# Part of the modulation products moved from ahead of the first mixer into its head loop

### What does this kernel compute?

```python
mod_l = jnp.split((jax.nn.silu(c) @ ada_w[layer] + ada_b[layer])[:, None, :], 6, axis=-1)
mod_c = jnp.split(jax.nn.silu(c_ctx) @ ada_w[layer] + ada_b[layer], 6, axis=-1)
h_lat = _modulate(xl, mod_l[0], mod_l[1])
h_ctx = _modulate(xc, mod_c[0], mod_c[1])
y_lat, y_ctx = _conformer_mlstm_mixer(h_lat, h_ctx, ...)
xl = xl + mod_l[2] * y_lat
xl = xl + mod_l[5] * _conv_ffn(_modulate(xl, mod_l[3], mod_l[4]), ...)
```

### What was edited?

- Only 4 chunks of layer 0 stand ahead of the mixer (`ada_first`). The 8 others and the 12 of layer 1 form one list of 20, done in the head loop in turns of 2 and 3, alternately in banks 7, 4 and 7; bank 4 also holds the turn's scores. Their rows go to `h` instead of `ada_rows`, copied by ScalarE.
- The start's table is cut in two: the columns needed at once are loaded first, then three weight slots, then `x`; the rest of the table follows after slot 8.
- VectorE begins the convolution taps between the weight remainders of units 10 to 19 (5 taps after a remainder, or one piece of the gate computation and 2 taps), 10 more after them, and 5 at each of 16 places in the loop (8 before).
- The squares of the heads are summed by ScalarE inside the loop; after it, transposes of the heads stand ahead of the variance, and the heads take `h[0:4]`, the convolution `h[4:8]` (the rows of the output weight are exchanged to match), with the input halves of the heads made before those of the convolution.

```diff
 PLAN = [
-    ("ada0", 24), ("ab_gates", 1), ("ab", 10), ("ada1", 24), ("ab_out", 4),
+    ("ada_first", 8), ("ab_gates", 1), ("ab", 10), ("ada_later", 40), ("ab_out", 4),
...
+    LATER = 2 * ADA_CHUNKS - FIRST
+    COUNTS = [2, 3] * HEADS_M
+    STARTS = [sum(COUNTS[:i]) for i in range(2 * HEADS_M + 1)]
+    def ada_product(pe, bank):
+        for half in range(2):
             w = pe.slots.take().rearrange("p (k c) -> p k c", k=4)
             for k in range(4):
-                mm = nc.tensor.matmul(ps[0:2, ada_row_bank(layer, chunk), :], silu_c[:, 4 * half + k, :], w[:, k, :],
+                mm = nc.tensor.matmul(ps[0:2, bank, :], silu_c[:, 4 * half + k, :], w[:, k, :],
                                       start=(half == 0 and k == 0), stop=(half == 1 and k == 3))
             mm.then_inc(slot_read, 1)
...
+    def ada_row_out(act, n, bank, row):
+        nc.scalar.activation(h[0:2, 4 + n % 4, :], ps[0:2, bank, :], ACT.Copy).then_inc(row, 1)
...
+    def later_product(pe, n, i):
+        j = n - STARTS[i]
+        if j == 1:
+            pe.eng.wait_ge(sem("m_decay_ready"), i + 1)
+        elif n == 0:
+            pe.eng.wait_ge(sem("mods0_ready"), 1)
+        elif j == 2:
+            pe.eng.wait_ge(sem("ada_later_row"), n - 1)
+        else:
+            pe.eng.wait_ge(sem("ada_later_row"), n if COUNTS[i - 1] == 3 else n - 1)
+        ada_product(pe, (7, 4, 7)[j])
...
+    def ada_first(norm_products, norm_squares, norm_scaling):
         def tensor(pe):
-            for chunk in range(ADA_CHUNKS):
-                if chunk == ADA_CHUNKS // 2:
+            pe.eng.wait_ge(sem("silu_c_ready"), 1)
+            for n in range(FIRST):
+                if n == FIRST // 2:
                     norm_products(pe)
-                ada_products(pe, 0, 2 * chunk, 2)
-                if chunk:
-                    ada_turns(pe, 0, chunk - 1, 1)
-            ada_turns(pe, 0, ADA_CHUNKS - 1, 1)
+                if n >= 2:
+                    pe.eng.wait_ge(sem("ada_first_row"), n - 1)
+                ada_product(pe, n % 2)
+                if n:
+                    turn(pe, n - 1)
+            turn(pe, FIRST - 1)
...
                 if i:
                     eng.wait_ge(sem("m_decay_ready"), i)
+                    eng.wait_ge(sem("ada_later_row"), STARTS[i - 1] + 2)
                 mm = nc.tensor.matmul(ps[:, 4, :], ident[rr, 64 * d + hd:64 * d + hd + 1].to_broadcast([HEADS_M, P]),
                                       neg[rr, :], start=True, stop=True)
                 mm.then_inc(sem("m_scores_done"), 1)
-                ada_products(pe, 1, 3 * i, 3)
+                for n in range(STARTS[i], STARTS[i + 1]):
+                    later_product(pe, n, i)
                 eng.wait_ge(sem("m_weights_ready"), i + 1)
                 if i:
                     eng.wait_ge(sem("m_h_taken"), i)
-                ada_turns(pe, 1, 3 * i // 2, 3 * (i + 1) // 2 - 3 * i // 2)
+                while turned < STARTS[i + 1] - 1:
+                    later_turn(pe, turned)
+                    turned += 1
...
+            pieces = [None, log_gates, gate_sums, gate_rows, gate_maxima, gate_ends]
+            for g in range(8 + C.buffers, 20):
                 C.rest(dve, g)
...
+                piece = pieces.pop(0) if pieces else None
+                if piece:
+                    piece()
+                taps(2 if piece else 5)
+            taps(10)
+            each = -(-len(order) // (4 * HEADS_M))
             for i in range(2 * HEADS_M):
...
-                taps(3 + 4 * i, 5 + 4 * i)
+                taps(each)
                 eng.wait_ge(sem("m_decay_ready"), i + 1)
...
-                taps(5 + 4 * i, 7 + 4 * i)
+                taps(each)
                 eng.wait_ge(sem("m_h_done"), i + 1)
...
         @block.sync
         def _(sp):
-            sp.dma_start(tab[:, :], table[:, 0:NRES]).then_inc(table_ready, 16)
+            sp.dma_start(tab[:, 0:NFIRST], table[:, 0:NFIRST]).then_inc(sem("table_first"), 16)
+            for s in range(NS):
+                sp.dma_start(ring[:, s, :], stream[s]).then_inc(weights_ready[s], 16)
+            sp.dma_start(x[:, :, :], x_in).then_inc(x_ready, 16)
             sp.dma_start(arena[:, ARENA - NTAB + NRES:ARENA], table[:, NRES:NTAB]).then_inc(sem("start_masks_in"), 16)
-            sp.dma_start(ring[:, 0, :], stream[0]).then_inc(weights_ready[0], 16)
-            sp.dma_start(x[:, :, :], x_in).then_inc(x_ready, 16)
-            for s in range(1, NS):
-                sp.dma_start(ring[:, s, :], stream[s]).then_inc(weights_ready[s], 16)
-            with sp.Fori(1, used // NS) as r:
+            for n in range(NS, 3 * NS):
+                sp.wait_ge(slot_read, n + 1 - NS)
+                sp.dma_start(ring[:, n % NS, :], stream[n]).then_inc(weights_ready[n % NS], 16)
+            sp.dma_start(tab[:, NFIRST:NRES], table[:, NFIRST:NRES]).then_inc(table_ready, 16)
+            with sp.Fori(3, used // NS) as r:
```

The end of the mixer on VectorE, ahead of the output projection:

```diff
-            N.wait(eng, "mean", 1)
-            eng.wait_ge(sem("m_ss_ready"), 1)
-            for b in range(4):
-                nc.vector.tensor_tensor(u[:, b, :], u[:, b, :], ps[:, 7, :], ALU.subtract)\
-                  .then_inc(N["centred"], 1)
             eng.wait_ge(sem("m_rms_ready"), 1)
             dve.add(nc.vector.reciprocal(small[:, 0:16], small[:, 16:32]))
             dve.settle()
...
-            cuts["ab_out"].rest(dve, 0)
+            N.wait(eng, "mean", 1)
+            for b in range(4):
+                nc.vector.tensor_tensor(u[:, b, :], u[:, b, :], ps[:, 7, :], ALU.subtract)\
+                  .then_inc(N["centred"], 1)
+            for hd in range(HEADS_M):
+                eng.wait_ge(sem("m_hT_done"), hd + 1)
+                nc.vector.scalar_tensor_tensor(h[:, hd, :], ps[:, hd, :], col("head_gain")[:, hd:hd + 1],
+                                               sig_o[:, hd, :], ALU.mult, ALU.mult).then_inc(sem("mix0_cat_h"), 1)
             N.wait(eng, "std", 1)
             dve.add(nc.vector.reciprocal(lfs, gi))
             dve.settle()
             N.wait(eng, "square", 4)
             for b in range(4):
                 nc.vector.tensor_tensor(u[:, b, :], u[:, b, :], lfs, ALU.mult).then_inc(N["scaled"], 1)
+            cuts["ab_out"].rest(dve, 0)
             for hd in range(HEADS_M):
-                eng.wait_ge(sem("m_hT_done"), hd + 1)
-                nc.vector.scalar_tensor_tensor(h[:, 4 + hd, :], ps[:, hd, :], col("head_gain")[:, hd:hd + 1],
-                                               sig_o[:, hd, :], ALU.mult, ALU.mult).then_inc(sem("mix0_cat_h"), 1)
+                cuts["ab_out"].input_rest(dve, hd, h[:, hd, :])
```

More of the change, by code:

```diff
@@ L350, in tensor @@
         def tensor(pe):
-            pe.eng.wait_ge(table_ready, 16)
+            pe.eng.wait_ge(sem("table_first"), 16)
         return dict(name="start", scalar=scalar, vector=vector, tensor=tensor)
[L358 to L376, removed]
+    LATER = 2 * ADA_CHUNKS - FIRST
@@ L380, in ada_products @@
                                       start=(half == 0 and k == 0), stop=(half == 1 and k == 3))
             mm.then_inc(slot_read, 1)
-    def ada_turns(pe, layer, first, count):
-        for chunk in range(first, first + count):
-            pe.eng.wait_ge(sem(f"ada{layer}_row"), chunk + 1)
-            if chunk:
[L389 to L410, removed]
-        dve.settle()
-        v = mods[:, layer, :, :].rearrange("p (a b) s -> p a b s", a=2)[:, :, 8:16, :]
-        nc.vector.tensor_scalar(v, v, 1.0, None, ALU.add).then_inc(sem(f"mods{layer}_ready"), 1)
@@ L416, in ada0, with ada_turn, first_row_out @@
-    def ada0(norm_products, norm_scaling):
+    def ada_turn(pe, n, cols, turned):
+        for j in range(4):
+            mm = nc.tensor.transpose(cols[:, 2 * j:2 * j + 2], h[0:2, 4 + n % 4, j * P:(j + 1) * P], ident[0:2, 0:2])
+        mm.then_inc(turned, 1)
+    def ada_row_out(act, n, bank, row):
+        nc.scalar.activation(h[0:2, 4 + n % 4, :], ps[0:2, bank, :], ACT.Copy).then_inc(row, 1)
+    def first_row_out(act, n):
+        slots_read(act.eng, "ada_first", 2 * (n + 1))
+        ada_row_out(act, n, n % 2, sem("ada_first_row"))
@@ new lines, in later_columns @@
+    def later_columns(n):
+        layer, chunk = divmod(n + FIRST, ADA_CHUNKS)
+        at = 400 + 8 * (chunk if layer else n)
+        return ps[:, 5 if layer else 6, at:at + 8]
+    def later_product(pe, n, i):
[9 more added lines that the diff above has]
+        ada_product(pe, (7, 4, 7)[j])
@@ new lines, in later_turn, with later_row_out, ada_vectors @@
+    def later_turn(pe, n):
+        pe.eng.wait_ge(sem("ada_later_row"), n + 1)
+        ada_turn(pe, n, later_columns(n), sem("ada_later_turned"))
+    def later_row_out(act, n, i):
+        slots_read(act.eng, "ada_later", 2 * (n + 1))
+        if n >= 4:
+            act.eng.wait_ge(sem("ada_later_turned"), n - 3)
+        ada_row_out(act, n, (7, 4, 7)[n - STARTS[i]], sem("ada_later_row"))
+    def ada_vectors(dve, layer, lo, hi, cols):
```

(133 more changed lines are left out.)

95 lines of the change are left out of this document (42 added, 53 removed).

### What did one profiled run look like?

One profiled execution on the slowest core, in us unless ns is written; L12 is line 12 of the kernel. 1 busy time (PEld: TensorE's weight loads), 2 busy tenths in 40 slices (PEclk: granted clock), 3 DMA queues, 4 the chain that ended last, 5 costly groups with the idle time before them and its releaser, 6 DMA issues.

```text
span 2947.3 us, 39038 instructions
## 1 busy us (share of the span) xinstructions
PE 2780.8 (94%) x14244; PEld 2195.6 (74%) x14244; DVE 1919.4 (65%) x2496; ACT 1508.2 (51%) x2157; POOL 17.8 (1%) x19
## 2 busy tenths in 40 slices
PE   8899978999989889998999999899999999999997
PEld 1374346888764489986999876788888888888886
DVE  0335854555224857656555456498988989889896
ACT  1222134323224544435544435387877878778785
POOL 0000000000000000000000100000000000000000
PEclk9999989999999999999999998899999999999999
DMA  7523521222222034432355430288988989889893
GB/s 284 201 86 114 187 99 71 101 91 95 94 78 97 19 123 168 181 129 72 143 186 184 139 125 26 86 331 352 358 345 336 374 343 368 340 341 370 337 374 144
DMA packets 80499, 581.51 MB, mean 197 GB/s; under 512 B 8832, under 2 KB 9984, under 8 KB 9984
## 3 DMA queue, kind: packets, MB, share of 16 engines
q1 hardware_dynamic: 80384, 579.90, 52.4%
HBM read 578.82 MB, written 1.05 MB: 197 GB/s over the span
## 4 chain that ended last, share of the span: by engine, by line
PE 87%; DVE 8%; ACT 3%; issue 1%; DMA 1%; SPq 0%; ACTq 0%; DVEq 0%
PE ps L2309 7%; PE ps L2307 7%; PE ps L2308 7%; PE ps L274 7%; PE ps L276 7%; PE ps L275 7%; PE ps L379 5%; PE ps L2334 3%; PE ps L2336 3%; PE ps L2335 3%; PE ps L966 3%; PE ps L967 3%; PE ps L965 3%; DVE parts L249 2%; PE ps L293 1%; PE ps L294 1%
## 5 line engine op out<-in xcount | busy, mean ns | idle before, releaser
L249 DVE TENSOR_TENSOR parts<-ring,parts 128x1024 fp32r<-128x1024 f32 x294 | 357.7, 1224 | 458.0 <-ACT parts L240 443.5
L240 ACT ACTIVATE parts<-ring 128x1024 fp32r<-128x1024 f32 x294 | 307.7, 1054 | 464.7 <-PE ps L276 208.7
L274 PE MATMUL ps<-parts 128*128 128x256 f32 (+1 forms) x1472 | 476.7, 324 | 7.2 <-DVE arena L1040 5.3
L275 PE MATMUL ps<-parts 128*128 128x256 f32 (+1 forms) x1472 | 469.9, 319 | 0.0
L276 PE MATMUL ps<-parts 128*128 128x256 f32 (+1 forms) x1472 | 469.7, 319 | 0.0
L2518 DVE TENSOR_TENSOR parts<-ring,parts 128x1024 fp32r<-128x1024 f32 x280 | 334.3, 1221 | 15.6 <-ACT parts L2372 1.6
L2372 ACT ACTIVATE parts<-ring 128x1024 fp32r<-128x1024 f32 x280 | 292.1, 1060 | 67.5 <-PE ps L2309 60.5
L274 PEld LDWEIGHTS ps<-parts 128*128 128x128 f32 x1472 | 280.6, 191 | 32.6 <-DVE arena L1040 9.4
L2307 PE MATMUL ps<-parts 128*128 128x512 f32 x752 | 298.3, 397 | 0.0
L275 PEld LDWEIGHTS ps<-parts 128*128 128x128 f32 x1472 | 280.6, 191 | 21.0 <-issue 1.2
L276 PEld LDWEIGHTS ps<-parts 128*128 128x128 f32 x1472 | 280.7, 191 | 19.7
(11 more groups left out here) (398 smaller groups left out, 4783.7 us busy)
## 6 DMA issues: line engine op xcount, KB each, us to landing
ring<-in_stream_dram SPq DMA_DIRECT2D x380, 1024.0 KB, 4.8
h<-in_stream_dram SPq DMA_DIRECT2D x112, 1024.0 KB, 5.0
arena<-in_stream_dram SPq DMA_DIRECT2D x56, 1024.0 KB, 4.9
x<-in_x_dram SPq DMA_DIRECT2D x1, 2048.0 KB, 14.4
tab<-in_table_dram SPq DMA_DIRECT2D x1, 1909.0 KB, 7.3
out_dram<-x SPq DMA_DIRECT2D x1, 1024.0 KB, 4.8
arena<-in_table_dram SPq DMA_DIRECT2D x1, 144.0 KB, 7.8
```

The lines of the kernel that those rows point to most:

```text
L240: nc.scalar.activation(self.w_lead[:, self.buffer(g)], units(ring[:, n % NS, :])[:, g % UPS], ACT.Copy)\
L249: nc.vector.tensor_tensor(self.w_rest[:, self.buffer(g)], units(ring[:, n % NS, :])[:, g % UPS], self.w_lead[:, self.buffer(g)].bitcast(F3 ...
L274: nc.tensor.matmul(dst, wl[:, k, :], xl, start=(k == 0), stop=False)
L275: nc.tensor.matmul(dst, wl[:, k, :], xr, start=False, stop=False)
```

### How long did it take before?

| what | value |
|---|---|
| median of 3 runs | 2946.73 us (2946.72 to 2948.15) |
| profiled execution, its own time | 2949.15 us |
| its span in the profile | 2947.3 us |
| mean granted clock of TensorE | 0.971 |
| TensorE matmuls busy | 2780.8 us (94%) |
| VectorE busy | 1919.4 us (65%) |
| ScalarE busy | 1508.2 us (51%) |
| first modulation of `h` begins | 111.20 us |
| matmuls of TensorE from 118 to 190 us (projections) | 290 records, busy 71.39 us |
| head loop begins (scores of the first head) | 249.62 us |
| first product of the output projection | 417.49 us |

### What was expected?

TensorE was taken to set the pace until 111 us and to be full in the loop, so only removed idle time counts: -5 - 8 - 5 - 4 = -22, so 2925 us, between 2913 and 2939.

### Faster or slower?

Run time went down by 1.2%.

| | before | after |
|---|---|---|
| median | 2946.72 us (2940.37 to 2948.15, 4 runs) | 2908.82 us (2908.11 to 2909.98, 4 runs) |
| ratio to the kernel before | | 0.9876, 95% interval 0.9859 to 0.9893 |
| profiled execution, and its span | 2949.15 us, 2947.3 us | 2909.98 us, 2908.1 us |
| mean granted clock of TensorE | 0.971 | 0.977 |

The change takes 37.9 us away, 1.2 to 1.3%. The runs of the kernel before spread over 10 us, those of the kernel after over 2 us, and the profiled execution of before lies at the upper end of its spread; so of the 39.2 us between the two spans a few belong to the execution that was profiled. Thirteen later runs of the kernel before had a median of 2943.39 us; against those the gain is 34.6 us.

The account below looks back on a forecast made before the run.

Parts of the forecast that it names:

- That moving the chunks is worth nothing: Start and head loop: 8 x 7.29 = 58 us leave the start and 58 us arrive in the loop.
- Start, forecast -5: Start: second weight slot usable from about 11.5 us instead of 19.02; fourth queues behind the input, taking some 3 us back.
- Projections, forecast -8: Projections: gate scans spread out remove TensorE's 4.6 us wait for a remainder, and about 3 us of lost clock.
- The clock part: Projections: about 3 us more gained from clock lost after the gap of 4.6 us.
- the danger: Projections: taps outlast a projection unit, ten remainders each come about 3 us late at lowered clock; about 2955 us.
- Loop, forecast -5: Head loop: two banks alternate for the products, so most of TensorE's 5.8 us wait for evicted modulation rows goes.
- That fewer taps in the loop free nothing: Head loop: fewer taps there free an engine that was not the limit; no gain counted.
- End of the mixer, forecast -4: End of the mixer: head squares and first four input pieces done earlier; 7.8 us wait for first remainders about halves.

### Why was the prediction right or wrong?

Forecast was a gain of 22 us to 2925 us, between 2913 and 2939; measured were 37.9 us and 2908.8 us. Each of the four stages got shorter, as forecast, but by more than forecast, and for the start and the end of the mixer not by the path that was given: the sum missed by 16 us, and the largest part of that is in the head loop. Between the two profiles, less 58.3 us for the eight chunks, the four stages gave 5.9, 10.2, 14.0 and 7.0 us; each part put back alone cost its own stage 6.5, 10.6, 11.8 and 7.5 us; forecast were 5, 8, 5 and 4.

**Main cause of the outcome.** TensorE sets the pace in the projections and in the head loop; in the start it waits for the first weights, and at the end of the mixer for a chain of VectorE and ScalarE. Four rearrangements took away times in which it stood still or ran at the lower clock. Put back one at a time, they cost 10.6 us (VectorE's order in the projections), 12.4 us (the second bank in the loop), 9.2 us (the order of the first transfers) and 8.8 us (the order at the end of the mixer). All put back together, with only the move of the eight chunks left, the kernel took 2944.9 us against 2943.4 us for the kernel before run beside it, a ratio of 1.000 (0.999 to 1.001).

**That moving the chunks is worth nothing** was the first claim, and it held, by that last kernel.

**Start, forecast -5.** Measured -5.9 between the traces, and 6.5 with the old order of transfers put back. The forecast was that the second weight slot is used at 11.5 us instead of 19.02 us (7.5 us) and that the fourth, queued behind the input, takes about 3 us back. The second slot was used at 12.82 us (6.2 us earlier), because TensorE was on the first slot until then, from 6.42 to 12.81 us; and the fourth took only 0.5 us back, because TensorE still had work from the three slots before it. Both terms missed, in opposite directions, so the nearness of 5 to 5.9 is partly luck. Nor did TensorE set the pace from the first microsecond, as the forecast says: in the kernel before it waited 13.0 us for the first two slots.

**Projections, forecast -8.** Measured -10.2 between the traces, and 10.6 with VectorE's old order put back. The mechanism held in both parts: with the gate computation in one piece TensorE waited the 4.6 us again, and the granted clock of the stage was 0.93 instead of 0.97. The clock part was priced at 3 us, for which the prediction gave no row; 7% of 138.4 us less 3% of 128.3 us is 5.8 us. About 2 us of that may not belong to the gap: behind a later wait of 1.9 us the clock fell to 0.66 in the kernel before and not in the kernel after, but it did in two other kernels without the gap, with one bank in the loop and with the old order of transfers, whose projections took 130.0 and 130.6 us. What was forecast of the danger, taps so long that they delay the remainders, did not come: no wait of TensorE for a remainder is left there but the two at its opening. The Trainium skill, page "TensorE: Matmul & The Clock Gate", section "Loop structure matters more than you think", says of a loop whose matmuls follow one another densely that it keeps TensorE warm, and of one with a long DMA wait ahead of each matmul that it runs cold. The traces agree for the wait of 4.6 us, here for VectorE: after it 5 us ran at 0.50 in all three kernels that have it.

**Loop, forecast -5: this is the step that failed most.** It was put as "two banks alternate for the products, so most of the 5.8 us goes". The mechanism was right, the term was mis-sized: with one bank put back the loop took 11.8 us more, 10.2 of them the bank's own, and between the two profiles the loop gained 14.0 us. The forecast also called 5.8 us the whole wait for rows that ScalarE copies out; another 1.4 us stood ahead of the products that turn the rows into columns. A pair of turns undisturbed took 33.63 us and would take 31.08 us at the new rate (45.66 less two chunks at 7.29), so 2.6 us go per pair, 10.2 us in four pairs, where the named waits are 5.8 and 1.4 us. The other 3 us of it stand under no wait: a chunk that starts after one takes 7.04 us and one in an unbroken run 6.90 us (20.69 for three), and the transposes cost 0.41 us for one chunk after a wait and 0.83 us for three in a row. The remaining 3.7 us are clock: the first and the last pair of before took 37.11 and 35.32 us against 33.63 us for the second, the first pair of after 47.15 us against 45.66 us. With one bank put back each undisturbed pair took 2.56 us more, again 10.2 us in four, and the other 1.6 us of the 11.8 were clock in the first pair. The clock is not the bank's: with only the move left, and one bank, the loop less its eight chunks took 134.2 us (192.50 less 58.3) at a granted clock of 1.00, against 139.84 us at 0.96 in the profile of the kernel before. So of the 14.0 us the second bank made 10.2, and the rest is lost clock that came and went from one profile to the next. The Trainium skill, page "Perfetto Trace Analysis", section "Matmuls", says that independent groups should rotate through PSUM banks so that one group's copy overlaps the next one's matmuls; the traces agree: one bank instead of two cost 0.5 us for each of 20 groups of 7 us.

**That fewer taps in the loop free nothing** held to the hundredth: with 7 instead of 5 taps at each place the loop took 184.15 us, as after.

**End of the mixer, forecast -4.** Measured -7.0 between the traces, and 7.5 with the old end put back; but the reason given, that the last wait halves, was wrong: this step failed in its mechanism too. The wait of 7.8 us for the first remainders did not halve, it is 8.5 us. What went are the waits before it, 3.0 us for the modulation vectors, 3.6 us for the heads and 1.4 us for the squares, of which 3.1 us are left, because ScalarE summed the squares inside the loop and the transposes fill the time in which the squares are made; and the chain from the standard deviation to the first product lost 4.9 us of VectorE's other work (3.4 and 2.65, less a remainder of 1.14 that moved behind the scaling). The higher clock of the stage (0.79 before, 0.92 after) did not make the gain: with all four parts put back it was 0.90 and the end took 27.84 us. Reading the last and longest wait as the price of the order was the fault: the chain of the stage would have shown it.

**The range** was too narrow on the fast side. The terms of the projections and the loop were taken from waits that the profile names, and both came out larger, because a wait taken from TensorE also gives back its restart and some clock; the start and the end came out larger too, by other paths. The misses lay on one side, so they added up.

### What carries over to other kernels?

Moving work from one full stretch of the limiting engine to another is worth nothing by itself, here 1.000; look for what the move lets you rearrange, and price each rearrangement by the stage's cost per unit of work (a chunk: 7.97, 7.69, 7.19 us) and not by the waits that the profile names, which gave 7.2 of 10.2 us in the loop and 4.6 of 10.2 us in the projections. When an engine that is off the limit has one long piece of work, cut it up between the short ones that the limiting engine waits for: 22 us of taps and 11 us of gates fitted between weight remainders, and TensorE waited for none of those remainders. Where small results leave by a copy, give them a second PSUM bank, even one that is borrowed for a part of each turn; it saved 0.5 us a chunk here.

### What did the runs show of the hardware?

What a short wait costs in clock differs from one profile to the next, although the waits are the same to a few hundredths of a microsecond. Three waits of TensorE stand in the traces of several kernels; this is the granted clock after each, in the kernels before and after and in the five that are the kernel after with the named part put back (the first 5 us behind the wait; for the wait at the loop's opening the second 5 us, where the fall is deepest):

| kernel | after 4.6 us (projections) | after 1.9 us (projections) | after 0.8 us (loop begins) |
|---|---|---|---|
| before | 0.50 | 0.66 | 0.56 |
| old order of VectorE | 0.50 | 0.66 | 1.00 |
| all four put back | 0.50 | 0.66 | 1.00 |
| one bank | no such wait | 0.66 | 0.55 |
| old order of transfers | no such wait | 0.66 | 1.00 |
| old end of the mixer | no such wait | 1.00 | 1.00 |
| after | no such wait | 1.00 | 0.75 |

The wait of 4.6 us cost clock in all three profiles that have it. The wait of 1.9 us cost clock in five of seven, with and without the longer one about 15 us before it, and the wait of 0.8 us in three of seven. In the kernel after the wait of 1.9 us (in the first of these two rows) leaves the clock at 1.00:

```profile
148.00:153.00 5.00, 3.11 (x15) 2.27 (x14) 4.11 (x6) 2.85 (x5) 0.00 (x0) 1.00 0.00 0
153.00:158.00 5.00, 5.00 (x24) 4.13 (x23) 2.77 (x5) 0.40 (x2) 0.00 (x0) 1.00 0.59 210
```

Where it falls, TensorE starts 15 products in the 5 us behind the wait and not 22, some 1.6 us less work at 0.23 us each. With the old order of transfers the projections took 2.3 us longer and the loop 1.7 us shorter than after, with the same waits in both; and all that comes after the next norm took from 2459.1 to 2465.8 us in the seven profiles though its program is the same. Why the same wait costs clock in one profile and not in another is not shown. A difference of 2 or 3 us in one stage of one profile therefore says nothing here; the sums and the timed medians do.

The first eight product records of the kernel took 6.04 us before and 6.39 us after, where eight took 3.59 us from 20.19 us on in the kernel after. The granted clock stands at 1.00 in all of these stretches; what makes the first ones slower is open.
